# Sliding attention in a decoder layer: the four far-edge blocks in one score bank, masked on the exponentials

**Profiler page.** The page is one execution under the profiler, slowest core; times in us unless marked ns, Lnnn a source line. Parts: engine busy times, 40 slices in busy tenths (PEclk is TensorE's granted clock), DMA queues, the critical chain, the costliest instruction groups (busy, mean ns, idle before and its releaser), DMA issues.

```text
span 1088.4 us, 27718 instructions; the slowest of 8 cores (1084.7 to 1088.4 us)
## 1 busy us (share of the span) xinstructions
PE 1046.2 (96%) x9556; PEld 620.1 (57%) x9556; DVE 550.4 (51%) x1145; ACT 681.1 (63%) x1320; POOL 283.0 (26%) x335
## 2 busy tenths in 40 slices
PE   3999999999999999999999999999999999999997
PEld 1467766665666666666666566666554444444443
DVE  4754664544555554456454456756432333722237
ACT  3856778888787888877888866787761112311123
POOL 1300325050553240272604072453124000000000
PEclk9999999999999999999999999999999999999999
DMA  8982200021200201240210008120436916800006
GB/s 272 268 142 35 53 20 8 27 45 39 49 22 22 46 22 27 45 76 26 35 34 7 21 16 147 41 50 17 113 81 152 192 28 153 285 26 1 1 1 232
DMA packets 56318, 78.23 MB, mean 72 GB/s; under 512 B 21400, under 2 KB 40888, under 8 KB 55544
## 3 DMA queue, kind: packets, MB, share of 16 engines
q1 hardware_dynamic: 46392, 50.62, 15.9%
q0 software_dynamic: 9792, 25.84, 14.5%
HBM read 81.31 MB, written 16.78 MB: 90 GB/s over the span
## 4 chain that ended last, share of the span: by engine, by line
PE 91%; DMA 2%; issue 2%; ACT 2%; DVE 1%; POOL 1%; SPq 0%; DVEq 0%; POOLq 0%; ACTq 0%
PE psb L703 20%; PE psb L512 20%; PE psb L596 14%; PE psb L624 9%; PE psb L478 9%; PE psb L673 5%; PE psb L499 5%; PE psb L487 3%; PE psb L599 2%; DMA s_wraw<-w_att 1%; PE psb L585 1%; PE psb L618 1%; PE psb L601 1%; DMA s_xt<-x 1%; ACT s_Q L728 1%
## 5 line engine op out<-in xcount | busy, mean ns | idle before, releaser
L786 ACT ACTIVATE s_Pb<-psb 128x512 bf16<-128x512 f32 (+1 forms) x928 | 492.1, 582 | 147.5 <-PE psb L596 56.1
L624 PEld LDWEIGHTS psb<-s_V,s_Pb 128*128 128x128 bf16 x3296 | 196.4, 97 | 126.6 <-issue 16.3
L512 PE MATMUL psb<-s_hT,s_wc 128*128 128x512 bf16 x1024 | 263.4, 379 | 0.0
L624 PE MATMUL psb<-s_V,s_Pb 128*128 128x65 bf16 x3296 | 239.8, 193 | 8.5 <-ACT s_Pb L786 5.3
L596 PE MATMUL psb<-s_Q,s_KS 102*128 102x512 bf16 (+3 forms) x576 | 192.0, 345 | 0.0
L1127 POOL TENSOR_TENSOR s_prod<-s_O_st,s_coef 128x768 f32<-128x768 f32 x64 | 96.3, 1505 | 279.6 <-DVE s_coef L998 279.6
L512 PEld LDWEIGHTS psb<-s_hT,s_wc 128*128 128x128 bf16 x1024 | 94.4, 97 | 80.3 <-issue 0.7
L478 PE MATMUL psb<-s_hT,s_wa 128*128 128x512 bf16 x512 | 129.4, 386 | 1.1 <-DVE s_hT L914 1.1
L703 PE MATMUL psb<-s_hT,s_wt 128*128 128x512 bf16 x512 | 120.9, 379 | 0.1
L596 PE MATMUL psb<-s_Q,s_KW 102*128 102x384 bf16 (+2 forms) x384 | 100.0, 287 | 0.6 <-issue 0.6
L987 DVE COPY s_O_st<-psb 128x260 f32<-128x260 f32 x128 | 54.5, 425 | 82.8 <-PE psb L624 81.3
(11 more groups left out here) (125 smaller groups left out, 1366.7 us busy)
## 6 DMA issues: line engine op xcount, KB each, us to landing
s_xt<-x SPq DMA_DIRECT2D x16, 512.0 KB, 13.1
s_wc<-w_conv POOLq DMA_DIRECT2D x32, 256.0 KB, 7.5
s_wt<-w_tail POOLq DMA_DIRECT2D x16, 512.0 KB, 17.7
s_xr<-x SPq DMA_DIRECT2D x16, 512.0 KB, 6.4
out<-s_os SPq DMA_DIRECT2D x15, 512.0 KB, 4.1
s_wa<-w_att POOLq DMA_DIRECT2D x11, 512.0 KB, 6.8
scr_a<-s_oas SPq DMA_DIRECT2D x32, 128.0 KB, 1.8
scr_b<-s_obt SPq DMA_DIRECT2D x16, 256.0 KB, 2.5
```

Source lines behind the costliest of these rows:

```text
L512: mm = tensor.matmul(bank[:, :], wc[s][:, k, :], hT[:, k, tcols(j.b)], start=(k == 0), stop=(k == 7))
L624: mm = tensor.matmul(acc[:, i * 65:(i + 1) * 65], P[:, at:at + 128], V2s[s.g % 2][:, p.kt, vb, :], start=(s.first and p.off == 0 and i == ...
L786: scalar.activation(P[:, 0:s.width], bank[:, 0:s.width], AF.Exp).then_inc(s_exp, 1)
```

**Starting point.**

| what | value |
| --- | --- |
| median time | 1089.19 us |
| profiled execution, its own time | 1089.45 us |
| its span on the slowest core | 1088.4 us |
| TensorE matmul busy | 1046.2 us (96%), 9556 instructions |
| ScalarE busy | 681.1 us (63%) |
| VectorE busy | 550.4 us (51%) |
| GpSimd busy | 283.0 us (26%) |
| chain that ended last | TensorE 91%, ScalarE 2%, VectorE 1% |
| granted TensorE clock of the cores | 0.995 to 0.999 |

**Task.**

```python
WINDOW = 512
...
d_w = tq[:, None] - w_pos[None, :]
s_w = jnp.einsum('bgrqd,bgkd->bgrqk', qb, kwb) - slopes * d_w.astype(f32)
p_w = masked_softmax(s_w, (d_w >= 0) & (d_w < WINDOW) & (w_pos[None, :] >= 0))
o_w = jnp.einsum('bgrqk,bgkd->bgrqd', p_w.astype(vwb.dtype), vwb)
```

**Change tried.** The four far-edge blocks of a unit go into one bank, the unit's first step (`low`), without identity products; the 16 other blocks fill the other four banks. `tri` becomes 3.38e38 inside the window and 0 outside. After the exponential VectorE takes the minimum with `tri` in place, in a buffer pair of its own (`Pls`). The values of this bank come last in the unit (`at`, the step after which they are issued, is `base + 7`; `pv` is a step's place in the order of values).

```diff
-    c["tri"] = np.where(k > t, 0.0, NEG).astype(np.float32)
+    c["tri"] = np.where(k > t, 3.38e38, 0.0).astype(np.float32)
...
+    def add_sliding(seg, G, hl):
+
+        nonlocal w, masked
+        acc, base = w % 2, n
+        step(seg, "w", G, hl, [(-4, 0, 0), (-3, 1, 1), (-2, 2, 2), (-1, 3, 3)], True, False, True, acc, masked, base + 4, base + 7)
+        for pos, spans in enumerate(([(-1, 0, 2), (3, 3, 3)], [(0, 0, 3)], [(-2, 0, 1), (2, 2, 3)], [(-3, 0, 0), (1, 1, 3)])):
+            step(seg, "w", G, hl, spans, False, pos == 0, False, acc, None, n - 1, n + 2)
+        held[acc] = ("w", w)
+        w += 1
+        masked += 1
...
-            add(G, "w", G, hl, [(-1,), (0,), (-4, 1), (-3, 2), (-2, 3)] if tg else [(0,), (1, 3), (2,)])
+            if tg:
+                add_sliding(G, G, hl)
+            else:
+                add(G, "w", G, hl, [(0,), (1, 3), (2,)])
...
+    if _s.low is not None:
+        LOWS[_s.n + 3] = _s
...
+    Pls = [ar("Pl%d" % i, [128, 512], BF16) for i in range(2)]
...
-                if lo:
-                    mm = tensor.matmul(bank[:, c1 - 128:c1], ident[:, :], tri[:, :], start=False, stop=True)
...
         tensor.wait_ge(s_exp, s.n + 1)
-        P, acc = Pbs[s.n % 4], PS[3 + s.acc]
+        if s.low is not None:
+            tensor.wait_ge(s_low, s.low + 1)
+        P, acc = probs(s), PS[3 + s.acc]
...
+            if s.n >= 3 and STEPS[s.n - 3].low is not None:
+                tensor.wait_ge(s_exp, s.n - 2)
...
-            if s.n >= 2:
-                pe_pv(STEPS[s.n - 2])
+            for v in VALUES.get(s.n, ()):
+                pe_pv(v)
...
+    def dve_low(s):
+        vector.wait_ge(s_exp, s.n + 1)
+        vector.tensor_tensor(probs(s).rearrange("p (i t) -> p i t", i=4), probs(s).rearrange("p (i t) -> p i t", i=4),
+                             tri[:, :].unsqueeze(1).to_broadcast([128, 4, 128]), op=ALU.min).then_inc(s_low, 1)
...
+            if n in LOWS:
+                dve_low(LOWS[n])
```

More of the change, by code:

```diff
@@ L108 @@
 JOB_BANKS = 3
-Step = namedtuple("Step", "n kind G g tg hl pieces width first last c w acc before")
+Step = namedtuple("Step", "n kind G g tg hl pieces width lead first last c w acc before low pv at")
 Piece = namedtuple("Piece", "kt r lo hi off")
@@ L120, in _plan_steps, with step @@
 def _plan_steps():
-    segs, n, c, w = {}, 0, 0, 0
+    segs, n, c, w, masked = {}, 0, 0, 0, 0
     held = {}
-    def step(seg, kind, G, hl, rs, first, last, acc):
+    def step(seg, kind, G, hl, spans, lead, first, last, acc, low, pv, at):
         nonlocal n
@@ L129, in step @@
         pieces, off = [], 0
-        for r in rs:
-            lo, hi = (0, 3) if kind == "c" else (max(0, r), min(3, r + 4) if kind == "w" else 3)
+        for r, lo, hi in spans:
             pieces.append(Piece(4 * tg + r, r, lo, hi, off))
@@ L134, in step @@
         segs.setdefault(seg, []).append(
-            Step(n, kind, G, G // 4, tg, hl, tuple(pieces), off, first, last, c, w, acc, held.get(acc) if first else None))
+            Step(n, kind, G, G // 4, tg, hl, tuple(pieces), off, lead, first, last, c, w, acc,
+                 held.get(acc) if first else None, low, pv, at))
         n += 1
-        if last:
-            held[acc] = (kind, c if kind == "c" else w)
     def compressed(seg, G, hl, acc):
         nonlocal c
-        step(seg, "c", G, hl, (0,), True, True, acc)
+        step(seg, "c", G, hl, ((0, 0, 3),), True, True, True, acc, None, n, n + 2)
+        held[acc] = ("c", c)
         c += 1
@@ L149, in add @@
         for pos, rs in enumerate(banks):
-            step(seg, kind, G, hl, rs, pos == 0, pos == len(banks) - 1, acc)
+            step(seg, kind, G, hl, [(r, max(0, r), 3) for r in rs], pos == 0, pos == 0, pos == len(banks) - 1, acc, None, n, n + 2)
             if nxt is not None and pos == (0 if len(banks) == 3 else 2):
                 compressed(seg, nxt, hl, 1 - acc)
+        held[acc] = (kind, w)
         w += 1
+    def add_sliding(seg, G, hl):
[7 more added lines that the diff above has]
+        masked += 1
     for hl in range(4):
@@ L249 @@
         if _s.kind == "w" and _s.last:
-            _at = max(_s.n + 2, JOB["n", _s.G, 0].n + 1) if _s.tg else _s.n + 2
+            _at = max(_s.at, JOB["n", _s.G, 0].n + 1) if _s.tg else _s.at
             assert _at < [q.n for q in SEGS[_seg] if q.kind == "s" and q.hl == _s.hl][0]
             SELS.setdefault(_at, []).append(_s)
+VALUES, LOWS = {}, {}
+for _s in STEPS:
+    if _s.low is not None:
+        LOWS[_s.n + 3] = _s
+for _s in sorted(STEPS, key=lambda q: q.pv):
+    VALUES.setdefault(_s.at, []).append(_s)
+assert [s.pv for n in sorted(VALUES) for s in VALUES[n]] == list(range(N_STEPS)) and max(VALUES) == N_STEPS + 1
 TAIL = [(half, cp, 2 * half + i, 2 * cp + e) for half in range(2) for cp in range(4) for i in range(2) for e in range(2)]
@@ L409, in build_nc @@
     s_pb, s_pbe, s_cm, s_hid, s_c2, s_kcv = [sem(n) for n in ("pebias_mm", "pebias", "cmp_mm", "cmp_hid", "cmp2_mm", "KCVC")]
-    s_S, s_exp, s_pv, s_O = [sem(n) for n in ("scores", "exp", "pv", "O_unit")]
+    s_S, s_exp, s_low, s_pv, s_O = [sem(n) for n in ("scores", "exp", "low_masked", "pv", "O_unit")]
     s_oc, s_r1, s_r2, s_ci, s_im = [sem(n) for n in ("O_cmp", "csum", "crecip", "cimp", "impacc")]
@@ L586, in pe_scores @@
         else:
-            if s.kind == "s" and s.first:
+            if s.kind == "s" and s.lead:
                 tensor.wait_ge(s_nq, 4 * s.G + s.hl + 1)
@@ L590, in pe_scores @@
             for p in s.pieces:
-                k0, lo = p.kt * 128, s.kind == "w" and 0 <= p.r + 4 <= 3
+                k0 = p.kt * 128
                 c0, c1, t0, t1 = p.off, p.off + 128 * (p.hi - p.lo + 1), q0 + 128 * p.lo, q0 + 128 * (p.hi + 1)
@@ L595, in pe_scores, with probs @@
                 if t1 > t0 + d:
-                    mm = tensor.matmul(bank[:, c0 + d:c1], K[0:102, k0:k0 + 128], Q[0:102, s.hl, t0 + d:t1], start=True, stop=not lo)
+                    mm = tensor.matmul(bank[:, c0 + d:c1], K[0:102, k0:k0 + 128], Q[0:102, s.hl, t0 + d:t1], start=True, stop=True)
                 if up:
                     mm = tensor.matmul(bank[:, c0:c0 + 128], K[:, k0:k0 + 128], Q[:, s.hl, t0:t0 + 128], start=True, stop=True)
-                if lo:
-                    mm = tensor.matmul(bank[:, c1 - 128:c1], ident[:, :], tri[:, :], start=False, stop=True)
         mm.then_inc(s_S, 1)
+    def probs(s):
+        return Pbs[s.n % 4] if s.low is None else Pls[s.low % 2]
     def pe_pv(s):
         tensor.wait_ge(s_exp, s.n + 1)
-        P, acc = Pbs[s.n % 4], PS[3 + s.acc]
+        if s.low is not None:
+            tensor.wait_ge(s_low, s.low + 1)
+        P, acc = probs(s), PS[3 + s.acc]
         if s.before:
@@ L636, in pe_attention @@
         for s in STEPS:
-            if s.G < 15 and s.kind == "w" and s.first and s.hl == 0:
+            if s.n >= 3 and STEPS[s.n - 3].low is not None:
+                tensor.wait_ge(s_exp, s.n - 2)
+            if s.G < 15 and s.kind == "w" and s.lead and s.hl == 0:
                 tensor.wait_ge(l_q[(s.G + 1) % 4], 16 * 2 * ((s.G + 1) // 4 + 1))
                 tensor.wait_ge(s_q, 4 * (s.G + 2))
-            if s.kind == "w" and s.first and s.hl == 0:
+            if s.kind == "w" and s.lead and s.hl == 0:
                 tensor.wait_ge(s_k, 4 * s.g + s.tg + 1)
@@ L646, in pe_attention @@
                 next(dense)
-            if s.n >= 2:
-                pe_pv(STEPS[s.n - 2])
-        pe_pv(STEPS[-2])
-        pe_pv(STEPS[-1])
+            for v in VALUES.get(s.n, ()):
+                pe_pv(v)
+        for n in (N_STEPS, N_STEPS + 1):
+            for v in VALUES[n]:
+                pe_pv(v)
     def tail_bank(m):
@@ L784, in act_attention @@
             scalar.wait_ge(s_S, s.n + 1)
-            P, bank = Pbs[s.n % 4], PS[s.n % 3]
+            P, bank = probs(s), PS[s.n % 3]
             scalar.activation(P[:, 0:s.width], bank[:, 0:s.width], AF.Exp).then_inc(s_exp, 1)
@@ L888, in dve_selection @@
         if w.tg == 0:
-            vector.wait_ge(s_pv, w.n + 1)
+            vector.wait_ge(s_pv, w.pv + 1)
             vector.memset(Q[64:96, w.hl, tcols(0)], 0.0).then_inc(s_nq, 1)
@@ L951, in dve_cmp @@
         c, acc = s.c, PS[3 + s.acc][:, 0:388].rearrange("p (i c) -> p i c", i=4)
-        vector.wait_ge(s_pv, s.n + 1)
+        vector.wait_ge(s_pv, s.pv + 1)
         if s.G >= 3:
@@ L1016, in dve_attention @@
                 pos += 1
[L1017 to L1021, removed]
+            for s in VALUES.get(n, ()):
+                if s.kind == "c":
+                    dve_cmp(s)
+                elif s.last:
+                    dve_unit(s)
+            if n in LOWS:
+                dve_low(LOWS[n])
             for w in SELS.get(n, ()):
```

**Effect.** Run time went up by 1.0%.

The changed kernel takes 1100.03 us (median of 4, 1099.64 to 1101.12) against 1089.1 us before: a ratio of 1.0101, with a 95% interval of 1.0089 to 1.0113. The profile is of the slowest core again: its span is 1098.2 us, and the profiled execution's own time is 1099.64 us.

What follows compares the result with a forecast made beforehand. TensorE, busy for 96% of the span, was taken as the bound. About 11 us for identity products, less 0.5 for extra pieces and about 0.5 for ScalarE waits, gave a 10 us gain: 1079.2 us, range 1076.8 to 1084.0.

Steps and rivals of the forecast that it cites:

- Removing 192 identity products frees about 11 us of TensorE: In 48 sliding units with far edges, four identity products fewer each: 192 x 0.057, about 11 us gained on TensorE.
- The price taken for one product: On TensorE, one identity product costs the step to the next start, 0.06 us, as its modelled 0.22 us overlaps neighbours.
- Cutting three wide products in two costs little: Three wide score products per unit, each cut in two on TensorE, cost the same; 0.5 us allowed for 144 extra pieces.
- About four steps lie between the mask's place and the values that need it, so little of it should reach TensorE: In each far-edge unit, about four steps separate VectorE's minimum from its values, so little of at most 36 us reaches TensorE.
- VectorE's idle half: VectorE was taken as busy for half of the span when given 48 minima, at most 36 us.
- The price of the minima, put at nothing on the path: 48 minima on VectorE, at most 36 us, little of it reaching TensorE; the forecast sum holds no term for them.
- The bound on their duration, at most 0.75 us each: Each 128x512 bf16 minimum on VectorE takes at most 0.75 us, from the nearest row, an elementwise product.
- New waits on ScalarE, 0.5 us: TensorE, now quicker, waits more for ScalarE's exponentials: about 0.5 us lost.
- The way to a slower time that the forecast named: VectorE delivers masks late, holding values 0.3 us in 48 units: 14 us lost against 10.5 gained, 1093 us; slower: chance 0.04.

**Why the prediction was wrong.**

The main cause: TensorE waits for the mask, because the mask stands behind other work in VectorE's queue. The forecast was 1079.2 us, the measurement 1100.03 us. With the mask left in VectorE's queue, but written aside so that TensorE need not wait for it, the kernel took 1089.97 us, about 10 us less than the change; with the mask issued two steps earlier it took 1088.77 us.

**Removing 192 identity products frees about 11 us of TensorE: right.** The kernel before without them, nothing else altered, ran at 0.9914 of its time (0.9891 to 0.9938), about 9.4 us faster. The price taken for one product, the 0.06 us between its start and the next, was right; the modelled 0.22 us of its row would have given 42 us.

**Cutting three wide products in two costs little: right.** The four 128-column blocks of the edge bank take 0.22 us from the first start to the next instruction's, as one 512-column product does. A sliding stretch with no wait for a mask shows the gain: from the first score product of the sliding units of the second group (G = 1) to the first of its selected units it took 16.50 us before and 15.70 us after. The views by window, before and then after, with the selected stretch that follows in the second line of each (us, busy time of TensorE, weight loads, VectorE, ScalarE, GpSimd, then granted clock, DMA share, GB/s):

```profile
120.60:137.10 16.50, 16.50 (x192) 11.37 (x189) 9.88 (x29) 13.10 (x24) 9.47 (x11) 1.00 0.05 14
137.10:163.30 26.20, 26.20 (x280) 16.62 (x278) 17.54 (x40) 20.16 (x39) 5.66 (x6) 1.00 0.07 21
```

```profile
119.80:135.50 15.70, 15.70 (x184) 10.84 (x181) 11.37 (x29) 13.04 (x24) 8.87 (x10) 1.00 0.07 19
135.50:166.00 30.50, 28.31 (x285) 17.45 (x282) 20.18 (x43) 20.17 (x39) 6.37 (x7) 0.94 0.06 18
```

The 0.8 us is gained, and lost several times over behind it: the selected stretch, in which the change alters no product but the last unit's edge values at its head, grows from 26.20 to 30.50 us. By the same boundaries, on the slowest core of each run, the twelve sliding stretches with far edges are together 3.1 us shorter (the last two are longer, with waits for masks inside them), and the twelve selected stretches behind them 14.2 us longer.

**"About four steps lie between the mask's place and the values that need it, so little of it should reach TensorE": this step failed.** It counted the steps between two instructions, and took VectorE's idle half as room. But VectorE takes its work in order, and the mask stood behind that step's evictions, convolution taps and copies. In one of the two longest waits of the change the exponentials were ready at 133.09 us, the mask began at 138.63 us and TensorE waited 2.19 us for it. TensorE waited for the mask in 8 of 48 units, 9.9 us in all. The Trainium skill, "Perfetto Trace Analysis", section "Tensor Engine Instruction (MATMUL, LD_WEIGHTS)", says that VectorE's execution queue is strictly first in, first out; the trace agrees, as the mask was ready for 5.5 us and went in its turn.

**The price of the minima, put at nothing on the path: mis-sized by 16 us.** Without the minima the changed kernel ran at 0.9950 of the time before; with them computed but not waited for, at 1.0002: nearly 6 us for their time in VectorE's queue, of which TensorE's longer waits for accumulators are 5 us (8.5 + 1.8 us against 4.6 + 0.7 us). With TensorE waiting for them as well it ran at 1.0101: 11 us more. The bound on their duration, at most 0.75 us each, held on average (0.61 us), though not for every one (up to 1.69 us); it did not help.

**New waits on ScalarE, 0.5 us: small, as forecast.** Waits for exponentials went from 5.3 us to 6.7 us, 1.4 us more.

**The way to a slower time that the forecast named was this one** (masks late in VectorE's order), with a chance of 0.04, spread as 0.3 us over all 48 units, 1093 us in all. It came as a few long waits in 8 units, and so it was to be found by following the queue in the crowded stretches, such as those with convolution taps. What the forecast did not name is the second part, the accumulators copied later.

**The lower clock is not the main cause.** After the wait of 2.19 us the granted clock fell on six of the eight cores (last section). But the mean granted clock, as the median of each die, is 0.996 in the change and 0.997 before: about 1 us of 1098, as an estimate. Cores 1 and 3, which had the same wait and kept their clock there, took 1096.3 and 1097.4 us, and the median of their die is 1097.0 us.

What stays open: the new order itself, with values last and the products split, seems to cost some 4 us, the difference between the kernel before without identity products (0.9914) and the change without its mask (0.9950). The intervals just overlap, and no run changed the order alone. In the traces of these two, waits for accumulators and for exponentials are each about 1 us longer with the new order.

**What to carry to other kernels.**

A dependency handed to an engine that works in order can cost the queue ahead of it, and not only its own duration: follow that engine's rows from the moment the data is ready to the place of the new instruction, in the most crowded stretch, before calling it off the path. An average of half busy says nothing on this. When the new instruction blocks the engine that sets the end, first try its place: here two steps earlier were worth 11 us, though at the earlier place VectorE waited 31.7 us for exponentials and the minima were slower. Even so the kernel only came back to its time before: what the minima cost in VectorE's queue has to be weighed against the products they save.

**What the runs showed of the hardware.**

The minimum of 128x512 bf16 took between 0.40 and 1.69 us. Each of the 20, of 48, that took over 0.5 us began while an instruction of GpSimd was running and ended 0.28 us after it. For the one that ran from 138.63 to 140.32, GpSimd's timeline shows:

```profile
138.12 1.92 POOL L1164 TENSOR_TENSOR s_prod<-s_O_st,s_coef 128x768 f32<-128x768 f32 x1
```

This product ended at 140.04. The Trainium skill, "SBUF — State Buffer", section "SBUF: two separate sides", states that a VectorE instruction with two inputs in SBUF and a GpSimd instruction that reads SBUF share a pair of ports: the one that starts first holds it for its whole length and the other blocks. The 20 minima fit that, but no run here took GpSimd's work away.

After the wait of 2.19 us, which began at 138.28, the granted clock of that core fell to half (2.4 to 1.2 GHz) for a while, and the selected stretch shows 0.94 above. From 140 to 146 us six of the eight cores show 0.72 to 0.77 in the change, and all eight 1.00 before. Cores 1 and 3 had the same wait (2.21 and 2.19 us) and kept their clock (1.00), so what decides it stays open. Core 1's stretch is this:

```profile
135.40:164.20 28.80, 26.59 (x283) 16.69 (x281) 20.12 (x44) 20.15 (x39) 6.43 (x7) 1.00 0.06 19
```

It is 28.80 us long against 30.50: the core whose clock fell took 1.7 us more.
